# Forget terms inside the head's own q·k product, and one fp32r product for both causal masks

## What was changed

`qT` gets one plane for each head. In each head's plane the 64 rows that its own q and k leave free hold the forget terms, so that one fp32 product gives both. The forget values are computed on all 128 rows (its small weight matrix is repeated in two column halves), VectorE stops at their running sum `f_sum`, and ScalarE writes the terms into `qT` and `kT` (`forget_rows`) and evicts q in halves of 64 rows. The mask, now -2^100 so that fp32r holds it exactly, is added to both diagonal blocks of a head by one fp32r product. The scores wait for all ten writes of `forget_rows`.

```diff
-        qT = sb("qT", [P, AW // P, T])
-        k_pad = sb("k_pad", [P, H, T])
+        qT = sb("qT", [P, H, T])
+        kT = sb("kT", [P, H, T])
...
+        forget_w = wf[:].rearrange("p k (o n) -> p k o n", o=1).to_broadcast([P, KT, 2, 64])
...
+            def forget_rows(l, heads):
+                act.wait_ge(S_["dve_f"], l + 1)
+                if heads[0] == 0:
+                    for o in range(2):
+                        r = slice(64 - 64 * o, 128 - 64 * o)
+                        act.activation(qT[r, o:H:2], f_sum[r].rearrange("p (o t) -> p o t", o=1).to_broadcast([64, H // 2, T]),
+                                       ACT.Identity, scale=f_scale[r, H:H + 1],
+                                       bias=f_shift[r, H:H + 1]).then_inc(S_["act_forget"], 1)
+                for hd in heads:
+                    o = hd % 2
+                    r = slice(64 - 64 * o, 128 - 64 * o)
+                    act.activation(kT[r, hd], f_sum[r], ACT.Identity, scale=f_scale[r, hd:hd + 1],
+                                   bias=f_shift[r, hd:hd + 1]).then_inc(S_["act_forget"], 1)
...
                     act.activation(v_sb[:, a], bank[a][:, :], ACT.Copy).then_inc(S_["act_v"], 1)
+                forget_rows(l, range(0, 4))
                 for b in range(2):
                     used(m0 + U_Q + b)
                     for a in range(2):
                         j = 2 * b + a
-                        act.activation(qT[:, j], halves(6 + b)[:, a], ACT.Identity,
-                                       bias=cols[:, l, QK + j:QK + j + 1]).then_inc(S_["act_qk"], 1)
+                        for o in range(2):
+                            r = slice(64 * o, 64 * o + 64)
+                            act.activation(qT[r, 2 * j + o], halves(6 + b)[r, a], ACT.Identity,
+                                           bias=cols[r, l, QK + j:QK + j + 1]).then_inc(S_["act_qk"], 1)
+                forget_rows(l, range(4, H))
                 mats(l, 0)
...
-            def forget_right(l, grp):
-                for h in range(4):
-                    hd = 4 * grp + h
-                    step(dve.tensor_scalar(f_right[0:64, h], f_sum[:], f_scale[:, hd:hd + 1], f_shift[:, hd:hd + 1],
-                                           ALU.mult, ALU.add), S_["dve_f"])
...
-                step(dve.tensor_tensor_scan(f_sum[:], ones_col[:].to_broadcast([64, T]), fz[:, 0], 0.0,
-                                            ALU.mult, ALU.add))
-                step(dve.tensor_scalar(f_left[0:64], f_sum[:], f_scale[:, H:H + 1], f_shift[:, H:H + 1],
-                                       ALU.mult, ALU.add), S_["dve_f"])
-                forget_right(l, 0)
+                step(dve.tensor_tensor_scan(f_sum[:], ones_col[:].to_broadcast([P, T]), fz[:, 0], 0.0,
+                                            ALU.mult, ALU.add), S_["dve_f"])
...
                 scan(l, 1)
-                forget_right(l, 1)
                 low_until(m0 + U_G + 4)
...
                     for q, at_, n in ((0, 0, P), (1, P, T)):
-                        o = bank[h][:, at_:at_ + n]
-                        pe.matmul(o, qT[:, hd // 2, q * P:(q + 1) * P], k_pad[:, hd, 0:n], start=True, stop=False)
-                        pe.matmul(o, f_left[:, q * P:(q + 1) * P], f_right[:, h, 0:n], start=False, stop=False)
-                        ins = pe.matmul(bank[h][:, at_ + n - P:at_ + n], ident[:], causal[:], start=False, stop=True)
-                    ins.then_inc(S_["pe_s"], 1)
+                        pe.matmul(bank[h][:, at_:at_ + n], qT[:, hd, q * P:(q + 1) * P], kT[:, hd, 0:n],
+                                  start=(q == 0), stop=False)
+                    diagonal = bank[h][:, :].rearrange("p (a b t) -> p a b t", a=2, t=P)[:, :, 0]
+                    pe.matmul(diagonal, ident_r[:], causal_r[:].rearrange("p (o t) -> p o t", o=1).to_broadcast([P, 2, P]),
+                              start=False, stop=True).then_inc(S_["pe_s"], 1)
```

More of the change, by code:

```diff
@@ L17 @@
 EPS = 1e-6
-MASKED = -1e30
+MASKED = -2.0 ** 100
 TWO_PI = 6.283185307179586
@@ L98, in hybrid_trunk @@
         mat_src = hn[:].rearrange("p a (b n) -> p (a b) n", n=512)
-        qT = sb("qT", [P, AW // P, T])
-        k_pad = sb("k_pad", [P, H, T])
+        qT = sb("qT", [P, H, T])
+        kT = sb("kT", [P, H, T])
         v_sb = sb("v_sb", [P, TT, AW])
-        f_left = sb("f_left", [P, T])
-        f_right = sb("f_right", [P, 4, T])
-        f_sum = sb("f_sum", [64, T])
+        f_sum = sb("f_sum", [P, T])
         probs = sb("probs", [P, 4, 384])
@@ L119, in hybrid_trunk @@
         hidden = probsT[:].rearrange("p a b -> p (a b)")[:, 0:4 * T].rearrange("p (r a t) -> p r a t", a=2, t=T)
-        small_hi = over("small_hi", [P, KT, 64], F32R, "probs")
-        small_lo = over("small_lo", [P, KT, 64], F32R, "probsT")
+        small_hi = over("small_hi", [P, KT, P], F32R, "probs")
+        small_lo = over("small_lo", [P, KT, P], F32R, "probsT")
         hidden_hi = over("hidden_hi", [P, 2, 2, T], F32R, "qT")
@@ L141, in hybrid_trunk @@
         unit_lo = over("unit_lo", [P, SPLIT_RING, UNIT], F32R, "arena", 4 * (MIX_ONLY + SPLIT_RING * UNIT))
-        e_out_hi = over("e_out_hi", [P, D], F32R, "k_pad", 4096)
+        e_out_hi = over("e_out_hi", [P, D], F32R, "kT", 4096)
         e_out_lo = over("e_out_lo", [P, D], F32R, "c_mat")
@@ L149, in hybrid_trunk @@
         causal = sb("causal", [P, P])
+        ident_r = sb("ident_r", [P, P], F32R)
+        causal_r = sb("causal_r", [P, P], F32R)
         mean_mat = sb("mean_mat", [P, P])
@@ L152, in hybrid_trunk @@
         c_mask = sb("c_mask", [P, 2, 8])
-        f_scale = sb("f_scale", [64, H + 1])
-        f_shift = sb("f_shift", [64, H + 1])
+        f_scale = sb("f_scale", [P, H + 1])
+        f_shift = sb("f_shift", [P, H + 1])
         NROW = 30 + 12 + 8 + 8 + 8 + CK * CW // P
@@ L160, in hybrid_trunk @@
         ldt_row = sb("ldt_row", [16, P])
-        ones_col = sb("ones_col", [64, 1])
+        ones_col = sb("ones_col", [P, 1])
         ldt = sb("ldt", [16, 2])
@@ L168, in hybrid_trunk @@
         wf = sb("wf", [P, KT, 64])
-        bf = sb("bf", [64, DEPTH])
+        forget_w = wf[:].rearrange("p k (o n) -> p k o n", o=1).to_broadcast([P, KT, 2, 64])
+        bf = sb("bf", [P, DEPTH])
         w_router = sb("w_router", [P, KT, NE])
         b_router = sb("b_router", [NE, 1])
-        g_final = qT[:].rearrange("p a t -> p (a t)")
-        fz = rot_tmp[0:64, 0]
+        g_final = qT[:].rearrange("p a t -> p (a t)")[:, 0:D]
+        fz = rot_tmp[:, 0]
         SC = DEPTH * NJ
@@ L225, in hybrid_trunk @@
                  "act_e_out dve_e_out pe_combined split_hi split_lo unit_used")
-        PER = dict(pe_f=1, act_qk=12, act_v=2, dve_fz=2, act_f=2, dve_f=9, act_u=2, act_cg=2, dve_cv=2,
+        PER = dict(pe_f=1, act_qk=16, act_v=2, dve_fz=2, act_f=2, dve_f=1, act_forget=10, act_u=2, act_cg=2, dve_cv=2,
                    pool_mats=8, pe_mats=8, act_mats=8, pool_phase=2, pe_bu=4, dve_bu=4, dve_scan=4, pool_back=4,
@@ L431, in _ @@
             link(pool.memset(f_shift[:], 0.0))
[L432 to L438, removed]
+            for r0 in (0, 64):
+                link(pool.memset(f_scale[r0:r0 + H, H:H + 1], 8.0))
+                link(pool.memset(f_shift[r0 + 32:r0 + 32 + H, H:H + 1], 1.0))
+                link(pool.affine_select(out=f_scale[:, 0:H], in_=f_scale[:, 0:H], compare_op=ALU.not_equal, fill=-8.0,
+                                        base=-32 - r0, pattern=[[-1, H]], channel_multiplier=1))
+                last = pool.affine_select(out=f_shift[:, 0:H], in_=f_shift[:, 0:H], compare_op=ALU.not_equal, fill=1.0,
+                                          base=-r0, pattern=[[-1, H]], channel_multiplier=1)
+                if r0 == 0:
+                    link(last)
+            const(last)
             link(pool.memset(conv_in[:], 0.0))
@@ L446, in forget_weights @@
                     pool.dma_start(wf[:, :, at_:at_ + H], k_tiles(t["w_in"][l][:, F_AT:U_AT])).then_inc(g["side_in"], 16)
+                for at_ in range(0, P, 32):
                     pool.dma_start(bf[at_:at_ + H, l:l + 1],
@@ L686, in _ @@
                 norm(2 * l, GM)
-                act.wait_ge(g["side_in"], 16 * (6 + 4 * l))
-                act.activation(small_hi[:], wf[:], ACT.Copy).then_inc(g["small_hi"], 1)
+                act.wait_ge(g["side_in"], 16 * (8 + 6 * l))
+                act.activation(small_hi[:].rearrange("p k (a n) -> p k a n", a=2), forget_w, ACT.Copy).then_inc(g["small_hi"], 1)
                 if l == 0:
@@ L720, in _ @@
                     used(m0 + U_K + b)
-                    if b == 0:
-                        act.wait_ge(g["pool_const"], 4)
                     for a in range(2):
@@ L726, in _ @@
                             r = slice(64 * o, 64 * o + 64)
-                            act.activation(k_pad[r, 2 * j + o], halves(6 + b)[r, a], ACT.Identity,
+                            act.activation(kT[r, 2 * j + o], halves(6 + b)[r, a], ACT.Identity,
```

(25 more changed lines are left out.)

## What the kernel has to compute

```python
def fox_attention(q, k, v, logf):          # 8 heads of 64, L = 256
    Fh = jnp.cumsum(logf, axis=1).transpose(0, 2, 1)
    ...
    def block(args):                       # query blocks of 128
        i, qi, Fi = args
        qpos = i * Q_BLOCK + jnp.arange(Q_BLOCK)
        s = jnp.einsum('bqhd,bkhd->bhqk', qi, kf) * scale
        s = s + Fi[..., None] - Fh[:, :, None, :]
        s = jnp.where(kpos[None, :] <= qpos[:, None], s, -jnp.inf)
        p = jax.nn.softmax(s, axis=-1)
        return jnp.einsum('bhqk,bkhd->bqhd', p, vf)
```

## Where the time went without the edit

| what | value |
|---|---|
| median time | 1727.18 us |
| profiled execution: time, span | 1728.31 us, 1726.5 us |
| busy share: TensorE, VectorE, ScalarE, GpSimd | 96%, 79%, 61%, 15% |
| chain that ended last, by engine | PE 73%, DVE 14%, POOL 6%, issue 4%, ACT 2% |
| mean granted TensorE clock | 0.984 of full |
| ScalarE eviction of a 64x256 `k_pad` half, 128x256 `qT` tile | 469 ns, 471 ns |
| VectorE `small_lo` of 128x512 (piece of the chain at 33.83 us) | 0.61 us |

### Profiler output for the unedited kernel

One profiled execution on the slowest core, in us unless ns is written; L12 is line 12 of the kernel. 1 busy time (PEld: TensorE's weight loads), 2 busy tenths in 40 slices (PEclk: granted clock), 3 DMA queues, 4 the chain that ended last, 5 costly groups with the idle time before them and its releaser, 6 DMA issues.

```text
span 1726.5 us, 24076 instructions
## 1 busy us (share of the span) xinstructions
PE 1655.7 (96%) x9104; PEld 1442.2 (84%) x9104; DVE 1356.6 (79%) x1157; ACT 1058.9 (61%) x988; POOL 258.1 (15%) x315
## 2 busy tenths in 40 slices
PE   6989899999999989799999999999999999999997
PEld 6979888999899988588888888888888888888885
DVE  6997466445589756788998987988988988978986
ACT  6545435433546442576776776776776767767775
POOL 2977500000365740000000000000000000000000
PEclk9989999999999999899999999999999999999998
DMA  7433344555444324799999999999999999999992
GB/s 204 156 98 99 106 165 158 189 179 194 155 149 137 98 91 142 268 370 339 363 357 349 359 362 345 350 370 340 349 367 342 356 364 344 356 352 358 352 373 108
DMA packets 236818, 453.77 MB, mean 263 GB/s; under 512 B 12890, under 2 KB 86906, under 8 KB 236746
## 3 DMA queue, kind: packets, MB, share of 16 engines
q1 hardware_dynamic: 235861, 451.51, 73.8%
q0 software_dynamic: 608, 1.21, 0.3%
q10 hardware_dynamic: 277, 0.08, 0.0%
HBM read 451.72 MB, written 1.05 MB: 262 GB/s over the span
## 4 chain that ended last, share of the span: by engine, by line
PE 73%; DVE 14%; POOL 6%; issue 4%; ACT 2%; DMA 1%; SPq 0%; DVEq 0%; ACTq 0%; POOLq 0%
PE bank L1355 22%; PE bank L1357 21%; PE bank L1356 21%; PE bank L1351 6%; DVE conv_acc L1054 3%; DVE raw_lo L889 2%; PE bank L1635 1%; DVE arena L1019 1%; DVE unit_lo L1186 1%; POOL arena L511 1%; ACT unit_hi L801 1%; POOL arena L512 1%; DMA arena<-in_w_in 1%; DVE arena L1008 1%; POOL arena L530 1%
## 5 line engine op out<-in xcount | busy, mean ns | idle before, releaser
L1186 DVE TENSOR_TENSOR unit_lo<-arena,unit_hi 128x2048 fp32r<-128x2048 f32 x336 | 764.2, 2289 | 126.7 <-ACT unit_hi L801 125.7
L801 ACT ACTIVATE unit_hi<-arena 128x2048 fp32r<-128x2048 f32 x336 | 643.9, 1919 | 214.0 <-PE bank L1357 214.0
L1355 PE MATMUL bank<-unit_hi,picked_hi 128*128 128x512 f32 x896 | 354.8, 396 | 1.7 <-DVE unit_lo L1186 1.6
L1357 PE MATMUL bank<-unit_hi,picked_lo 128*128 128x512 f32 x896 | 350.0, 391 | 0.0
L1356 PE MATMUL bank<-unit_lo,picked_hi 128*128 128x512 f32 x896 | 349.3, 390 | 0.0
L1355 PE MATMUL bank<-hT_hi,raw_hi 128*128 128x256 f32 x960 | 280.1, 292 | 18.3 <-DVE raw_lo L889 12.3
L1356 PE MATMUL bank<-hT_lo,raw_hi 128*128 128x256 f32 x960 | 275.4, 287 | 0.0
L1357 PE MATMUL bank<-hT_hi,raw_lo 128*128 128x256 f32 x960 | 275.3, 287 | 0.0
L889 DVE TENSOR_TENSOR raw_lo<-arena,raw_hi 128x2048 fp32r<-128x2048 f32 x83 | 198.1, 2391 | 98.1 <-ACT raw_hi L579 97.3
L1355 PEld LDWEIGHTS bank<-hT_hi,raw_hi 128*128 128x128 f32 x960 | 188.1, 196 | 22.4 <-issue 16.3
L1355 PEld LDWEIGHTS bank<-unit_hi,picked_hi 128*128 128x128 f32 x896 | 168.4, 188 | 38.1 <-DVE unit_lo L1186 4.6
(11 more groups left out here) (318 smaller groups left out, 1893.0 us busy)
## 6 DMA issues: line engine op xcount, KB each, us to landing
arena<-in_moe_w_gate SPq DMA_DIRECT2D x112, 1024.0 KB, 7.0
arena<-in_moe_w_up SPq DMA_DIRECT2D x112, 1024.0 KB, 7.1
arena<-in_moe_w_down SPq DMA_DIRECT2D x112, 1024.0 KB, 6.8
arena<-in_w_in SPq DMA_DIRECT2D x42, 1024.0 KB, 5.0
arena<-in_ffn_w_gate SPq DMA_DIRECT2D x11, 1024.0 KB, 5.2
arena<-in_ffn_w_up SPq DMA_DIRECT2D x11, 1024.0 KB, 5.2
arena<-in_ffn_w_down SPq DMA_DIRECT2D x11, 1024.0 KB, 4.9
arena<-in_w_o SPq DMA_DIRECT2D x8, 1024.0 KB, 4.8
```

The lines of the kernel that those rows point to most:

```text
L801: act.activation(unit_hi[:, q], unit_raw[:, r], ACT.Copy).then_inc(g["split_hi"], 1)
L1186: dve.tensor_tensor(unit_lo[:, q], unit_raw[:, r], unit_hi[:, q].bitcast(F32), ALU.subtract).then_inc(g["split_lo"], 1)
L1355: pe.matmul(o, lhs_hi, rhs_hi, start=first, stop=False)
L1357: return pe.matmul(o, lhs_lo, rhs_hi, start=False, stop=last)
```

## Expected

The prediction took VectorE's order ahead of the second scan to bound the mixing part, not TensorE: 2.2 - 0.6 - 0.4 = 1.2 us in layer 0 plus 6.0 - 1.0 = 5.0 us in layer 1, together 6.2 us: 1721 us, range 1714 to 1727 us.

## Measured

The edit hardly moved the run time (-0.2%).

The changed kernel takes 1723.77 us in the median of 12 runs, the kernel before, beside it, 1726.51 us (12 runs): 2.7 us or 0.16% by the medians, a ratio of 0.998 with a 95% interval of 0.9972 to 0.9988. The profiled execution has a span of 1722.6 us where before it was 1726.5 us. Two single runs among those of the experiments, at 4264 us (the kernel before) and 7462 us (TensorE's part alone), are slow ones and left out of the ratios.

The account below looks back on a forecast made before the run.

Parts of the forecast that it names:

- TensorE's saving is worth nothing by itself: Score groups: 3.5 us saved in each of four, about 14 us, almost none of it expected in the end time.
- Layer 0 gives 1.2 us by VectorE: VectorE ahead of layer 0's second scan: 2.2 us of removed work, less 0.6 us small_lo and 0.4 us waiting on ScalarE.
- the doubled small_lo: VectorE in layer 0: the doubled small_lo was to cost 0.6 us against the saving.
- the charge for ScalarE: VectorE waiting on ScalarE's added work ahead of raw_hi: 0.4 us in layer 0, 1 us in layer 1.
- Layer 1 gives 5.0 us by VectorE: VectorE from layer 1's first forget term to the next weight split: 6.0 us removed, less 1.0 us waiting on ScalarE.
- ScalarE's added work, 8 us a layer: ScalarE, both layers: q in eight pieces and ten forget writes add some 8 us a layer, before raw_hi units.
- The case that these writes hold VectorE and TensorE by some 6 us a layer: ScalarE's writes before raw_hi cost more than VectorE saves, giving 1731 us; slower by over 0.2% was given 0.06.

Follow-up runs that it names:

- TensorE's part alone: Kernel before, with forget products left out and one fp32r product adding both masks, VectorE and ScalarE work kept: 1728.58 us against 1727.59 us, ratio 1.0003.
- VectorE's part alone: Kernel before, with VectorE's nine forget writes of each layer left out and nothing in their place: 1722.65 us against 1727.59 us, ratio 0.9972.

## Review

### Why the prediction was right in direction and too large

The forecast was 1721 us from 1727.18 us, a gain of 6.2 us; the measured gain is 2.7 us by the medians (1726.51 to 1723.77 us), and 6.2 us lies outside its interval of 2.1 to 4.8 us. The time itself came within 3 us of the forecast, but the two terms that the gain was added up from were both too large, and over 1 us of what was measured was in neither.

**TensorE's saving is worth nothing by itself: right.** I put it at 3.5 us for each of four score groups and expected it to become waiting. The trace has 3.85 us for the first group. With TensorE's part alone the kernel took 1728.58 us against 1727.59 us (ratio 1.0003, interval 0.9993 to 1.0013), and TensorE stood 9.4 us in layer 0 for VectorE's rotations instead of 2.7 us.

**Layer 0 gives 1.2 us by VectorE: wrong.** The step was that VectorE's own order runs the chain up to the second scan, so that its 2.2 us of forget writes come off the end. From this I took 0.6 us for the doubled small_lo (VectorE's rest of the forget weights) and 0.4 us for waiting on ScalarE. It gave 0.1 us: the first rotation starts at 92.32 us and before at 92.42 us. Two things are enough for that, each by itself, the first by a run and the second by the sum 2.2 - 0.5 - 1.6 = 0.1 us. The first is a limit that the prediction did not have: the rotation needs GpSimd's first phase table, done at 92.21 us before and 92.11 us after. VectorE and GpSimd came within 0.2 us of each other, and the chain, which follows only the later one, showed nothing of the other. With VectorE's writes left out and nothing put in their place VectorE stood 7.0 us for that table and the rotation started at 92.16 us. The second is the size of the charge for ScalarE: its first six forget writes, and later work, held VectorE by 1.6 us (1.39 and 0.20 us) and not 0.4 us, while small_lo cost 0.5 us, near what I had put. With one raw_hi (ScalarE's rounded copy of a weight unit, which VectorE needs) moved ahead of the writes VectorE came at 89.5 us, stood 3.4 us for GpSimd, and the kernel took 1723.81 us. So ScalarE's hold was real, and taking it away gave nothing at the rotation, since GpSimd's limit stood behind it.

**Layer 1 gives 5.0 us by VectorE: direction right, size wrong.** The term was the 5.97 us from the first forget write to the next split, less 1 us for ScalarE. It gave 1.3 us (first rotation 525.11 against 526.37 us), and VectorE did not wait for ScalarE in the stretch at all. The writes took 5.97 us because GpSimd's 128x512 products ran beside them; with the last six of those products left out the same five writes took 2.2 us. When the writes go, the work behind them moves up beside the same products: a split took 2.95 us where it had taken 2.29 us, and eight taps 7.7 us where they had taken 3.25 us. With VectorE's writes alone left out, and no work added to ScalarE, layer 1's own gain was 1.65 us. The slowness belonged to the stretch, not to the instructions that stood in it, and a stretch stays when they leave. With those products left out of the changed kernel as well, VectorE did wait 3.5 us for ScalarE, against the 1 us charged; in the changed kernel itself GpSimd's slowing of the taps hid that.

The Trainium skill, "SBUF — State Buffer", section Who interferes with whom, says that a VectorE instruction with two SBUF inputs contends with a GpSimd instruction that reads SBUF. The taps, which have two, agree: 0.40 us each alone, 0.95 us each on the average of the eight that moved up beside GpSimd's products. For the forget writes, which have one such input beside their columns of scale and shift, the case rests on the run with those products left out: 0.43 us each instead of 1.2 us.

**ScalarE's added work, 8 us a layer: too low.** ScalarE is busy 19.1 us longer, 9.6 us a layer. Four forget writes of 64x256 take 2.47 us where four evictions of that size take 1.95 us; I had priced them alike. The case that these writes hold VectorE and TensorE by some 6 us a layer, with 1731 us, did not come: VectorE's hold between the running sum and the first rotation was 1.6 us in layer 0 and nothing in layer 1. The Trainium skill, "ScalarE: Activation LUTs", section What ACT_TABLE_LOAD costs, gives each per-partition scale or bias operand about 93 ns; the writes have two such operands, the evictions one, and the trace has about 0.13 us between them. That is more than the 93 ns, and not a clean test of it, since the writes read SBUF and the evictions PSUM.

**The clock was left out of the sum.** Behind GpSimd's last turned state in layer 1 TensorE, which had stood 4.1 us for it before and 2.7 us after, multiplies 20 listed products in 7.41 us before, at a mean granted clock of 0.62 of full, part at 1.2 and part at 2.4 GHz, and in 6.27 us after, at 0.73. That is 1.1 us of the 2.6 us by which the mixing part of layer 1 ends earlier. That the change brings this is not shown, as each kernel has one traced execution. The run with VectorE's part alone got 1.3 us in layer 0 and 1.4 us in layer 1 in the same way; the changed kernel got nothing in layer 0 (7.46 against 7.40 us); with one raw_hi moved it was the other way round (5.99 us in layer 0, 7.39 us in layer 1); and the kernel before with GpSimd's last products left out had 6.27 us in layer 1. Over whole executions the changed kernel's mean granted clock is not higher but a little lower (0.979 to 0.985, before 0.982 to 0.987).

**Main cause.** The gain is small because the time taken off TensorE (15 us) and VectorE (12 us) lies in a part of the kernel where both in the end wait for GpSimd, or run beside it, and each saving ran into that. In layer 0 nothing was kept: the first rotation needs GpSimd's phase table, done at 92.1 us, and came at 92.3 us instead of 92.4 us; VectorE then waits 11.6 us for GpSimd's second table, before 2.5 us. In layer 1 the 5.97 us of writes gave 1.3 us, since GpSimd's products slowed down what moved up in their place. Of the 2.6 us by which the mixing part of layer 1 ends earlier, the clock gave 1.1 us, and 0.2 us came between the first rotation and the last turned state. That the small sum is these three was read from one trace of each kernel at the marks named; the medians alone (2.7 us, with an interval of 2.1 to 4.8 us) could not tell them apart.

### What to carry to other kernels

Where two producers end within some tenths of a microsecond of each other (here VectorE at 92.4 us and GpSimd at 92.2 us), the chain names one, and the most that shortening it can give is the distance to the other: look up when every operand of the waiting instruction was ready. Price an instruction to be removed at no more than it takes in a quiet stretch (0.43 us), not at what it takes beside GpSimd (1.2 us): its successor inherits the neighbour. Even the quiet price was an upper bound here, 2.2 us for five writes of which 1.3 to 1.65 us came back. And work moved to a third engine is paid at the next thing that engine has to hand over; in layer 1 that was hidden by GpSimd and came out (3.5 us of waiting) when GpSimd was quiet.

### What was not expected of the hardware

- Taking 2.2 us of writes off VectorE in layer 0, with nothing put in their place, brought VectorE to the first rotation 7.3 us earlier (85.1 against 92.4 us). In that run taps moved out of the stretch in which GpSimd has its wider products: eight of them took 4.66 us instead of 6.61 us, the last four 3.32 us instead of 5.28 us.
- GpSimd is hit as well: a 128x512 product of about 1.1 us took 2.97 us beside a 128x2048 split in the changed kernel, at 492.43 us, and 3.3 us for the first one behind the second scan of layer 0.
- One fp32r product over both diagonal blocks (256 columns) adds about 0.12 us to a head (0.77 us from start to start, of which the head's two fp32 products, of 128 and 256 columns, take 0.65 us at their spacing before); the two fp32 mask products took 0.44 us.
